# Value banks saved ahead of, or behind, the hi copy of the third query weight chunk

**Profile.** The page is one execution under the profiler, slowest core; times in us unless marked ns, Lnnn a source line. Parts: engine busy times, 40 slices in busy tenths (PEclk is TensorE's granted clock), DMA queues, the critical chain, the costliest instruction groups (busy, mean ns, idle before and its releaser), DMA issues.

```text
span 272.3 us, 3944 instructions; the slowest of 8 cores (269.2 to 272.3 us)
## 1 busy us (share of the span) xinstructions
PE 262.0 (96%) x1484; PEld 220.5 (81%) x1484; DVE 177.5 (65%) x247; ACT 167.4 (61%) x241; POOL 24.8 (9%) x42
## 2 busy tenths in 40 slices
PE   8999999599999999999999999999999999999991
PEld 3788888379999999999879747778888888888881
DVE  3557712537953106458974565898999797977974
ACT  4467776665402037055556676669989697697842
POOL 5000000002010013131232310000000000000000
PEclk9999999999999999999999999999999999999998
DMA  6998999629922000000799999069999999999802
GB/s 174 271 325 290 328 302 292 211 84 255 354 81 77 2 0 0 2 0 2 231 285 318 339 346 330 8 239 274 222 352 331 351 341 338 276 337 339 310 0 77
DMA packets 17363, 59.20 MB, mean 217 GB/s; under 512 B 2352, under 2 KB 2864, under 8 KB 17344
## 3 DMA queue, kind: packets, MB, share of 16 engines
q1 hardware_dynamic: 17200, 58.74, 66.5%
q10 hardware_dynamic: 144, 0.20, 0.2%
HBM read 58.41 MB, written 0.52 MB: 216 GB/s over the span
## 4 chain that ended last, share of the span: by engine, by line
PE 71%; DMA 13%; DVE 5%; SPq 4%; issue 3%; ACT 2%; DVEq 0%; ACTq 0%
PE psum L1173 19%; PE psum L1324 16%; PE psum L1358 14%; DMA row<-x_rows 7%; DMA raw<-w_all 4%; PE psum L1267 3%; PE psum L1158 3%; PE psum L1218 2%; PE psum L1119 2%; PE psum L1204 2%; PE psum L1250 2%; DMA x_raw<-xt 2%; PE psum L1235 2%; PE psum L1103 1%; DMA head<-head 1%
## 5 line engine op out<-in xcount | busy, mean ns | idle before, releaser
L777 DVE TENSOR_TENSOR rc_lo<-raw,rc_hi 128x1024 fp32r<-128x1024 f32 x49 | 57.0, 1219 | 7.7 <-ACT rc_hi L580 7.6
L1173 PE MATMUL psum<-xt_hl,rb_hi 128*128 128x320 f32 (+2 forms) x224 | 51.1, 316 | 0.2 <-DVE k_tail L859 0.2
L580 ACT ACTIVATE rc_hi<-raw 128x1024 fp32r<-128x1024 f32 x49 | 48.4, 1048 | 1.5 <-DMA raw<-w_all 1.4
L777 DVE TENSOR_TENSOR rb_lo<-raw,rb_hi 128x1024 fp32r<-128x1024 f32 x33 | 39.4, 1220 | 13.2 <-ACT rb_hi L580 12.8
L580 ACT ACTIVATE rb_hi<-raw 128x1024 fp32r<-128x1024 f32 x33 | 33.9, 1053 | 12.4 <-PE psum L1173 7.5
L1173 PEld LDWEIGHTS psum<-xt_hl,rb_hi 128*128 128x128 f32 x224 | 37.9, 188 | 0.5 <-issue 0.4
L1173 PE MATMUL psum<-xt_hl,rb_lo 128*128 128x320 f32 (+2 forms) x112 | 35.3, 315 | 0.0
L1071 PE MATMUL psum<-wv_hi,xt_hl 128*128 128x512 f32 x112 | 34.9, 391 | 0.0
L1071 PEld LDWEIGHTS psum<-wv_hi,xt_hl 128*128 128x128 f32 x112 | 21.0, 188 | 4.5
L1071 PE MATMUL psum<-wv_lo,xt_hl 128*128 128x512 f32 x56 | 21.8, 389 | 0.0
L684 ACT ACTIVATE a_buf<-psum 128x384 f32<-128x384 f32 (+5 forms) x14 | 7.1, 505 | 23.1 <-PE psum L1235 17.0
(11 more groups left out here) (208 smaller groups left out, 486.0 us busy)
## 6 DMA issues: line engine op xcount, KB each, us to landing
raw<-w_all SPq DMA_DIRECT2D x91, 512.0 KB, 13.0
row<-x_rows SPq DMA_DIRECT2D x9, 512.0 KB, 6.5
x_raw<-xt SPq DMA_DIRECT2D x6, 520.0 KB, 9.8
x_raw<-xt SPq DMA_DIRECT2D x2, 256.0 KB, 4.8
x_tok<-x_rows SPq DMA_DIRECT2D x1, 512.0 KB, 12.8
g_final_b<-g_final SPq DMA_DIRECT2D x1, 512.0 KB, 10.8
head<-head SPq DMA_DIRECT2D x1, 396.0 KB, 3.5
x_raw<-xt SPq DMA_DIRECT2D x1, 264.0 KB, 4.4
```

The source lines that it names most:

```text
L580: nc.scalar.activation(parts(n)[0], raw[raw_slot(n)][:], ACT.Copy).then_inc(hi_done, 1)
L777: nc.vector.tensor_tensor(lo, raw[raw_slot(n)][:], hi.bitcast(F32), ALU.subtract).then_inc(lo_done, 1)
L1173: ins = nc.tensor.matmul(dst, w, x, start=(k == 0 and i == 0), stop=(k == KT - 1 and i == len(passes) - 1))
```

**Starting point.**

| what | value |
| --- | --- |
| time, median of 3 runs | 275.29 us (275.06 to 276.01) |
| profiled execution, span of the slowest core | 272.3 us |
| spans of the eight cores in it | 269.2 to 272.3 us |
| PE busy | 262.0 us (96%) |
| DVE busy | 177.5 us (65%) |
| ACT busy | 167.4 us (61%) |
| chain that ended last | PE 71%, DMA 13%, DVE 5% |
| of it DMA row<-x_rows, raw<-w_all | 7%, 4% |

**Reference program.**

```python
h = jnp.concatenate([meta, x], axis=1)
u = rms_norm(h, g_mix[i]) @ w_in[i]
c_b, c_c, c_x, p_in, q, k, v = jnp.split(u, SPLITS, axis=-1)
y_conv = c_b * causal_dwconv(c_c * c_x, w_conv[i])
y_pool = multiscale_pool(p_in, w_pool[i], pool_scale[i])
y_attn = stick_breaking_attention(to_heads(q), to_heads(k), to_heads(v))
h = h + jnp.concatenate([y_conv, y_pool, y_attn], axis=-1) @ w_out[i]
m = rms_norm(h, g_mlp[i]) @ w_up[i]
h = h + jnp.square(jax.nn.relu(m)) @ w_down[i]
```

**Patch.** ScalarE's eight `save_v` stand ahead of `split_hi(6)`, the hi copy of the third query weight chunk. No instruction is added or removed.

```diff
             split_hi(5)
             act.wait_ge(x_lo_done, len(X_PARTS))
-            split_hi(6)
             act.wait_ge(r_tok_made, 1)
             act.wait_ge(sq_made, ROWS)
 ...
             for b in range(NB):
                 save_v(b, b)
+            split_hi(6)
             act.wait_ge(v_ready, NB + 1)
             nc.scalar.activation(v_meta[0:N_META, :], psum[META_LO:META_LO + N_META, 2, :], ACT.Copy).then_inc(v_meta_made, 1)
             split_hi(7)
```

**Estimate beforehand.** TensorE was taken as bound by ScalarE's order, with 2.79 us idle to go on one core; lessened for the other cores, 2.4 us off 275.29 gave 272.9 us, range 271.9 to 274.3.

**Effect.** Change in run time: -0.43%.

The changed kernel took 274.16 us (median of 21 runs) beside 275.80 us for the kernel before (21 runs). The ratio is 0.9957, with a 95% interval from 0.9937 to 0.9978: about 1.2 us faster, half of the 2.4 us that were forecast.

A forecast was written before the change was run, and what follows sets the result against it.

The forecast's parts named there:

- The mechanism: Before the first meta matmul: ScalarE copied the third query chunk, awaiting its DMA, before saving a bank; 2.79 us idle.
- Two us of slack: Third query chunk's hi copy, moved behind the saves: ready near 54.6 us, needed only at 56.8.
- The step that failed: Behind the third query chunk: loads wait for TensorE's own progress, no DMA in the chain, so the gain lasts to the end.
- The term for the other cores: Spans were 269.2 to 272.3 us; cores whose third chunk landed earlier had less idle time to lose, lessening the gain.
- The price of the wait: Idle time before the first meta matmul: the whole 2.79 us of this core should go.

**Why the prediction was right in direction and too large in size.**

**The mechanism was right.** The prediction said that TensorE was held up by ScalarE's order: the hi copy of the third query chunk waited for a DMA, and behind it stood the saves that free a PSUM bank for the matmuls of the meta tokens. Taking the saves out from behind that copy is the main cause of the measured gain of about 1.2 us. On core 2, the slowest in the profile before, the idle time ahead of the first meta matmul went from 2.79 us to none, and with only the three needed saves moved ahead the kernel gained about as much as with all eight (ratios 0.9924 and 0.9957, with intervals that overlap). In the other direction, making the copy wait for one more load cost 1% (278.22 us).

**The delayed copy was not missed.** Two us of slack were forecast for the hi copy of the third query chunk in its new place. In the profile after, no core's TensorE waited for a query chunk.

**The step that failed** is that behind this point the loads wait for TensorE's own progress, no DMA stands in the chain, and so the gain, put at 2.4 us, should last to the end. That no load stood in the chain late was true of the one execution that the trace shows; how far the loads were from standing in it was not asked. In the changed kernel weight loads of about 20 us do stand in it on two or three cores of eight, and they start behind VectorE's lo copies, which free their buffers, and not behind TensorE. In the MLP stage 8 chunks of 512 KB are used in 11.35 us (from one group of 24 down matmuls to the next, 202.76 to 214.11 us, on a core whose late loads were cut to half and which waited for none), which is about 370 GB/s. What core 2 received after the change is seen in its table of stretches (the last two numbers are the DMA share and GB/s):

```profile
200.00:220.00 20.00, 20.00 (x94) 16.55 (x93) 17.86 (x18) 16.73 (x22) 0.00 (x0) 1.00 0.99 327
220.00:240.00 20.00, 20.00 (x94) 16.55 (x93) 17.19 (x16) 16.32 (x20) 0.00 (x0) 1.00 0.98 333
240.00:252.00 12.00, 12.00 (x57) 9.94 (x56) 9.83 (x10) 8.90 (x12) 0.00 (x0) 1.00 1.00 322
```

The DMA engines are busy throughout at about 330 GB/s, less than the 370 GB/s used, so the stage lives on chunks loaded ahead, and these last almost exactly to the end. On the same core of the kernel before the same stretches read 344, 321 and 334 GB/s, and there it sufficed. The Trainium skill (HBM Reference, Specifications) gives two cores of a pair that both stream about 358 GB/s each; the 322 to 333 GB/s measured here, with all cores streaming, agree with such a share and lie a little below it. After the change two or three of eight cores lost 0.8 to 1.7 us in the last 60 us; on core 2 all of it fell on the last four chunks. With half or a quarter of the weight bytes in that stretch no core of the changed kernel lost time to a load, and its runs had a mean of 272.98 us instead of 273.94, while the kernel before gained nothing from half the bytes (275.49 us, ratio 1.0005). With half the bytes on both sides the change is worth about 2.3 us; with full loads this tail takes some of that back. How much is known only roughly: runs beside each other gave 0.82 us (standard error 0.40) for a quarter of the bytes in the changed kernel, and 0.31 (0.44) for half of them against the kernel with three saves moved ahead.

**The term for the other cores was too small.** The prediction took 0.4 us off for cores that had less idle time to lose. The profile that it was read from already gives more. Core 4 ended at 270.9 us and had only 0.19 us to lose:

```profile
51.74 0.43 PE L1103 MATMUL psum<-wv_hi,x_meta 128*48 128x512 f32 x1 [0.19 <-ACT v_all L616]
```

Each core's end less its own idle time there is at most 270.7 us, that of core 4, so the end of that execution could fall by about 1.6 us and not by 2.4. In the profile after, the slowest core was again one that had nothing to do with the wait: its value stage began late, with a pause of 1.84 us for x and eight matmuls at 3.26 instead of 2.00 us, and it ended at 272.3 us like the slowest core before. Such a core sets a floor that the change does not touch.

**The price of the wait was under-read as well.** On eight cores, two of the old order with half the late bytes and six of the run whose copy waited for one more load, the pause before the meta matmuls was followed by a lower clock, and it cost 1.4 to 2.3 us more than its own length, counted up to the MLP's groups behind 185 us and so ahead of the late loads. The profile of before showed none of this (granted clock 1.00 on all cores from 46 to 70 us), so its 2.79 us were a bound for one execution and not for all. This works for a larger gain. That the change is worth 2.3 us with half the late bytes, close to the 2.4 us forecast, is therefore in part luck: the term for the other cores and the price of the wait were both too small, and they work against each other.

What stays open is why the old order did not run into the tail limit in its profile, although its loads came at much the same rate. It was not shown whether late cores find more bandwidth once others are done; the cores that lost time were neither always the earliest nor always the latest at their first meta matmul.

**What to carry to other kernels.**

An engine that copies in program order should do what frees another engine before a copy that waits for a DMA; the copy was free to move because its own user came later. Before a gain early in the program is counted to the end, compare what a later stage uses per us with what its loads deliver: a stage that runs on a dwindling store of loaded chunks can give part of it back, although no load stands in its chain yet. On eight cores the end is that of the slowest one, so take each core's end less the idle time that it has to lose: the largest of these is the floor.

**What the runs showed of the hardware.**

A pause of TensorE can cost more than its length. Of ten pauses of over 2 us ahead of the meta matmuls in these profiles, eight were followed by matmuls at 0.63 us instead of 0.39 and by granted clocks down to 0.56 over 6 us; the pauses of 2.79 us (the kernel before) and 2.5 us were not. The Trainium skill (TensorE: Matmul & The Clock Gate, Part 1) has an idle engine at 1.2 GHz and a busy one at 2.4 GHz; matmuls of 0.63 us started 0.43 us apart and those of 0.39 us 0.23 us apart, nearly twice as far, which agrees with the two levels.
